# Tail cores' two streams side by side; rows scaled on GpSimd, transposed by DMA, modulated in place

## The diff under test

F and M streams of a tail core get a list of their own in which three M tiles stand beside four F tiles, from F tile 2 on. The scaled rows are made on GpSimd, all but the first pair of chunks; one DMA transpose for each 128 rows writes them into h; then VectorE applies scale and shift in place, all eight 256-column pieces. The convolution's columns start at 16 instead of 4 in `hT`. The next load of rows is issued behind the transpose and no longer behind the scaling. Head cores keep their order of steps.

```diff
+DT_BESIDE = [0, 1, 3]
...
+BESIDE = """
+me.-1.0 sl.-1.4 tf.-1.0 xd.-1.0 ev.F.0.0 ev.F.0.1 mx.-1.1 hc.0 g.0.0 ge.0.0 tf.-1.1 me.-1.1 xb.0.0 xa.0.0 v.0.0 tb.-1
+bt.-1 xb.0.1 dt.0 xd.-1.1 ms.-1 u.0.0 tp.0.0 hd.-1 vs.0.0 xa.0.1 sq.F.1 sl.0.0 tp.0.1 sl.0.1 vn.0.0 xb.0.2 xa.0.2 dq.0
+g.0.1 ue.0.0 hu.-1 tp.0.2 u.0.1 xb.0.3 ge.0.1 g.0.2 ue.0.1 dp.0 cu.0 rv.F.1 xs.F.1 xa.0.3 tp.0.3 ce.0 sl.0.2 sl.0.3
...
+    def beside(k0, m0):
+
+        for token in BESIDE:
+            kind, rest = entry(token)
+            if kind in ("sq", "rv", "xs", "tr", "ev"):
+                S, at = rest[0], rest[1] + (k0 if rest[0] == "F" else m0)
+                add(at < (nf if S == "F" else nm) and (S == "M" or at > 2), kind, S, at, *rest[2:])
+            elif kind in ("g", "ge", "u", "ue", "v", "vs", "vn", "mx", "me"):
+                add(rest[0] + m0 >= 0, kind, rest[0] + m0, *rest[1:])
+                add(token == "vn.1.0" and m0 == 0, "gt", 0)
+            else:
+                k = rest[0] + k0
+                if kind == "dt" and rest[0] in DT_BESIDE:
+                    with_dt[k] = m0 + DT_BESIDE.index(rest[0])
+                add(kind != "sl" or k > 1, kind, k, *rest[1:])
+                if kind == "ce":
+                    add(4 <= k < 10, "wl", k - 4)
+
...
+        part1(0)
+        part1(1)
+        for step in (("sq", "M", 0), ("rv", "M", 0), ("xs", "M", 0), ("tr", "M", 0, 0), ("ev", "M", 0, 0),
+                     ("tr", "M", 0, 1), ("ev", "M", 0, 1)):
+            add(True, *step)
+        for q in range((nf - 2) // 4):
+            beside(2 + 4 * q, 3 * q)
+        add(True, "sl", nf - 1, 4)
+        add(True, "me", nm - 3, 0)
+        add(True, "hl", 0)
+        with_dt[nf] = nm - 2
+        part1(nf)
+        last_of_part1(nf + 1)
     else:
...
-        if p[0] == "xs" and p != rows[-1]:
-            with_loads.append(("ld",) + rows[rows.index(p) + 1][1:])
-    return with_loads
+        if p[0] == "tr" and p[3] == 1 and ("xs",) + p[1:3] != rows[-1]:
+            with_loads.append(("ld",) + rows[rows.index(("xs",) + p[1:3]) + 1][1:])
+    return with_loads, with_dt
...
-        hT = [sb("hT0", [128, 8, 260], BF16), sb("hT1", [128, 8, 260], BF16)]
+        hT = [sb("hT0", [128, 8, C0 + 256], BF16), sb("hT1", [128, 8, C0 + 256], BF16)]
...
+                    elif kind == "tr" and step[3] < chunks(step[1], step[2]):
+                        _, S, s, j = step
+                        p = pair_no(S, s)
+                        if S == "F":
+                            if s >= 2 and j == 0:
+                                e.wait_ge(x_full, 2 * N["xb"][("xb", s - 2, 4)])
+                                e.wait_ge(halo_in, s)
+                                b_, n_ = g_use[("dt", s - 2)]
+                                e.wait_ge(g_full[b_], n_)
+                            dst, c0 = hT[s % 2], C0
+                        else:
+                            if s >= 2 and j == 0:
+                                b_, n_ = g_use[("u", s - 2, 3)]
+                                e.wait_ge(g_full[b_], n_)
+                                e.wait_ge(d_hM[s % 2], 16 * (s // 2))
+                            dst, c0 = hM[s % 2], 0
+                        e.wait_ge(xs_full, 2 * (p - 1) + j + 1)
+                        e.dma_start_transpose(out=dst[:, :, c0 + 128 * j:c0 + 128 * j + 128], in_=xs[j][:]).then_inc(d_tr[j], 16)
...
+                    elif kind == "xs" and pair_no(*step[1:]) > 1:
+                        _, S, s = step
+                        p = pair_no(S, s)
+                        e.wait_ge(rstd1, p)
+                        for j in range(chunks(S, s)):
+                            e.tensor_tensor(out=xs[j][:], in0=xin[j][:], in1=small[:, 4 + j:5 + j].to_broadcast([128, D]), op=ALU.mult
+                                            ).then_inc(xs_full, 1)
...
-                    if kind == "tr":
-                        _, S, s, h = step
-                        p = pair_no(S, s)
-                        e.wait_ge(xs_full, 2 * (p - 1) + chunks(S, s))
-                        slot = g_take(step)
-                        for j in range(chunks(S, s)):
-                            for kc in range(4):
-                                r = e.transpose(out=psGb[slot][:, kc * 256 + j * 128:kc * 256 + j * 128 + 128],
-                                                in_=xs[j][:, (4 * h + kc) * 128:(4 * h + kc + 1) * 128], identity=identB)
-                        r.then_inc(g_full[slot], 1)
-                    elif kind == "xb":
...
-                            if p > 1 and j == 0:
-
-                                key = ("tr",) + prev_pair[(S, s)] + (1,)
-                                slot, c_ = g_use[key]
-                                e.wait_ge(g_full[slot], c_)
                             if p > 1:
+                                e.wait_ge(d_tr[j], 16 * (p - 1))
                                 e.wait_ge(var1, p - 1)
...
-                    elif kind == "ev" and step[3] == 0:
-                        _, S, s, h = step
-                        slot, c_ = g_use[("tr", S, s, 0)]
-                        if pair_no(S, s) == 1:
...
-                                r = e.activation(out=dst[:, kc, c0:c0 + 256], in_=psGb[slot][:, kc * 256:(kc + 1) * 256],
-                                                 func=AF.Identity, scale=gm[:, kc, 0:1], bias=modfm[:, kc, 0:1])
-                        r.then_inc(g_free[slot], 1)
...
-                        norm_scale(step)
                         if pair_no(*step[1:]) == 1:
+                            norm_scale(step)
...
-                    elif kind == "ev" and step[3] == 1:
+                    elif kind == "ev":
                         _, S, s, h = step
-                        slot, c_ = g_use[("tr", S, s, 1)]
-                        if S == "F":
-                            if s >= 2:
-                                e.wait_ge(x_full, 2 * N["xb"][("xb", s - 2, 4)])
-                                e.wait_ge(halo_in, s)
-                                b_, n_ = g_use[("dt", s - 2)]
-                                e.wait_ge(g_full[b_], n_)
-                            dst, c0 = hT[s % 2], 4
-                        else:
-                            if s >= 2:
-                                b_, n_ = g_use[("u", s - 2, 3)]
-                                e.wait_ge(g_full[b_], n_)
-                                e.wait_ge(d_hM[s % 2], 16 * (s // 2))
-                            dst, c0 = hM[s % 2], 0
-                        e.wait_ge(g_full[slot], c_)
-                        for q in range(4):
-                            kc = 4 + q
+                        p = pair_no(S, s)
+                        dst, c0 = (hT[s % 2], C0) if S == "F" else (hM[s % 2], 0)
+                        for j in range(chunks(S, s)):
+                            e.wait_ge(d_tr[j], 16 * p)
+                        for kc in range(4 * h, 4 * h + 4):
                             if (S, s) == ("M", nm):
                                 for sq in range(4):
-                                    r = e.tensor_scalar(out=dst[:, kc, sq * 32:(sq + 1) * 32],
-                                                        in0=psGb[slot][:, q * 256 + sq * 32:q * 256 + (sq + 1) * 32],
-                                                        scalar1=gm[:, kc, 1 + sq:2 + sq], scalar2=modfm[:, kc, 1 + sq:2 + sq],
-                                                        op0=ALU.mult, op1=ALU.add)
+                                    cols = dst[:, kc, sq * 32:(sq + 1) * 32]
+                                    r = e.tensor_scalar(out=cols, in0=cols, scalar1=gm[:, kc, 1 + sq:2 + sq],
+                                                        scalar2=modfm[:, kc, 1 + sq:2 + sq], op0=ALU.mult, op1=ALU.add)
                             else:
-                                r = e.tensor_scalar(out=dst[:, kc, c0:c0 + 256], in0=psGb[slot][:, q * 256:(q + 1) * 256],
-                                                    scalar1=gm[:, kc, 0:1], scalar2=modfm[:, kc, 0:1], op0=ALU.mult, op1=ALU.add)
-                        r.then_inc(g_free[slot], 1)
+                                cols = dst[:, kc, c0:c0 + 256]
+                                r = e.tensor_scalar(out=cols, in0=cols, scalar1=gm[:, kc, 0:1], scalar2=modfm[:, kc, 0:1],
+                                                    op0=ALU.mult, op1=ALU.add)
+                        r.then_inc(h_ready, 1)
```

More of the change, by code:

```diff
@@ L15 @@
 EPS = 1e-6
+C0 = 16
 FULL = 32
@@ new lines @@
+xb.1.0 g.0.3 ge.0.3 xa.1.0 xs.M.1 tr.M.1.0 ue.0.2 xd.0.0 tp.1.0 vn.0.1 ev.M.1.0 u.0.3 xb.1.1 xa.1.1 tr.M.1.1 ev.M.1.1
+ue.0.3 sq.F.2 tf.0.1 tb.0 sl.1.0 mx.0.0 xd.0.1 bt.0 tp.1.1 g.1.0 ge.1.0 me.0.0 sl.1.1 dt.1 dq.1 xb.1.2 xa.1.2 tp.1.2
+dp.1 rv.F.2 ms.0 v.1.0 hu.0 vs.1.0 xb.1.3 xa.1.3 xs.F.2 cu.1 tp.1.3 u.1.0 u.1.1 ce.1 sl.1.2 sl.1.3 xb.1.4 xa.1.4 vn.1.0
+g.1.1 ue.1.0 v.1.1 ge.1.1 tr.F.2.0 tr.F.2.1 mx.0.1 tp.1.4 ue.1.1 sl.1.4 tb.1 tf.1.0 ev.F.2.0 ev.F.2.1 bt.1 hc.2 xb.2.0
```

(179 more changed lines are left out.)

40 lines of the change are left out of this document (9 added, 31 removed).

## The computation

```python
# x_prompt (4, 8192, 1024), x_sample (32, 32, 1024); all weights of one layer
mod = silu(c) @ w_ada + b_ada
shift, scale, gate = split(mod, 3)
h = rms_norm(x, g_pre) * (1 + scale) + shift
z, xbc, dt_raw, u, v, gt = split(h @ w_in)          # 1024, 1536, 16, 1024, 1024, 1024
xs, bm, cm = split(silu(causal_conv4(xbc)))
dt = softplus(dt_raw + dt_bias)
y, state = ssd_scan(xs, dt, -exp(a_log), bm, cm, state)   # 16 heads x 64, state 128, in order of time
ssd_out = (y + d_skip * xs) * silu(z)
gmlp_out = silu(gt) * u * (tril(w_s) @ layer_norm(v) + b_s)   # in chunks of 128 positions
mix = concat(ssd_out, gmlp_out) @ w_out
out = x + gate * rms_norm(mix, g_post)
```

## Where the time went without the edit

| | |
|---|---|
| profiled execution | 1524.23 us, span of its slowest core (core 5) 1522.3 us |
| tail cores 1, 3, 5, 7, span | 1517.8, 1516.6, 1522.3, 1520.5 us |
| head cores 0, 2, 4, 6, span | 1482.6, 1483.3, 1486.5, 1486.6 us |
| TensorE, VectorE, ScalarE, GpSimd busy on core 5 | 87%, 64%, 54%, 37% |
| first matmul with the gate weights `wg` (M tile 0) | 252.1 us on core 5, 88.1 us on core 4 |
| first matmul of part 2 with `wz` | 837.7 us on core 5, 629.8 us on core 4 |
| transposes on TensorE, 128x128 | 520 on core 5, 296 on core 4 |

### Profiler output for the unedited kernel

One profiled execution on the slowest core, in us unless ns is written; L12 is line 12 of the kernel. 1 busy time (PEld: TensorE's weight loads), 2 busy tenths in 40 slices (PEclk: granted clock), 3 DMA queues, 4 the chain that ended last, 5 costly groups with the idle time before them and its releaser, 6 DMA issues.

```text
span 1522.3 us, 32285 instructions; the slowest of 8 cores (1482.6 to 1522.3 us)
## 1 busy us (share of the span) xinstructions
PE 1331.2 (87%) x11138; PEld 945.4 (62%) x11138; DVE 971.8 (64%) x2009; ACT 820.5 (54%) x1433; POOL 568.1 (37%) x436
## 2 busy tenths in 40 slices
PE   3776677999999999999798599999999999999775
PEld 1455555767777777777676456666666666666532
DVE  0155776757777777777575537766677666776533
ACT  1155665646556655665554355566655666556531
POOL 0210101222222222222211146665666656666364
PEclk9877888999999999999999879999999999999888
DMA  6996112112433444212112232221212211222012
GB/s 187 219 187 180 48 30 88 65 57 84 112 86 110 112 112 111 77 65 84 56 43 70 75 116 84 84 84 70 84 65 76 84 61 66 85 84 77 30 65 111
DMA packets 71495, 136.40 MB, mean 90 GB/s; under 512 B 9213, under 2 KB 44039, under 8 KB 71327
## 3 DMA queue, kind: packets, MB, share of 16 engines
q1 hardware_dynamic: 51935, 98.01, 18.7%
q0 software_dynamic: 19392, 36.21, 11.1%
HBM read 116.83 MB, written 34.19 MB: 99 GB/s over the span
## 4 chain that ended last, share of the span: by engine, by line
PE 57%; DVE 18%; issue 9%; ACT 7%; POOL 5%; DMA 4%; SPq 1%; DVEq 0%; ACTq 0%; POOLq 0%
PE psX L1041 14%; PE psO L1237 13%; PE psG L999 11%; DVE acc L1579 8%; PE psO L1064 4%; POOL EW L934 2%; DVE tmpo L1790 2%; DMA wx<-w_in 2%; ACT EW L1478 2%; PE psG L1110 2%; DVE xs L1509 2%; PE psG L1202 1%; ACT acc L1342 1%; DVE stats L1634 1%; POOL small L949 1%
## 5 line engine op out<-in xcount | busy, mean ns | idle before, releaser
L1579 DVE SCALAR_TENSOR_TENSOR acc<-psX,smallc,acc 128x256 f32<-128x256 f32 (+1 forms) x1008 | 408.8, 472 | 80.4 <-ACT acc L1342 80.4
L1041 PE MATMUL psX<-hT,wx 128*128 128x259 bf16 (+1 forms) x2688 | 338.4, 281 | 41.2 <-DVE acc L1579 33.0
L1041 PEld LDWEIGHTS psX<-hT,wx 128*128 128x128 bf16 x2688 | 260.7, 100 | 106.5 <-issue 51.6
L1342 ACT ACTIVATE acc<-psX,smallc 128x256 f32<-128x256 f32 (+1 forms) x336 | 182.8, 558 | 192.3 <-PE psX L1041 190.7
L934 POOL TENSOR_TENSOR EW<-EW,mCBT 128x1024 bf16<-128x1024 bf16 x58 | 122.6, 2125 | 179.1 <-ACT EW L1478 179.1
L834 POOL TENSOR_TENSOR small<-small,smallc 128x2 f32<-128x2 f32 (+1 forms) x33 | 23.0, 697 | 379.1 <-DVE small L1519 379.1
L1364 ACT ACTIVATE bufA<-acc 128x512 bf16<-128x512 f32 (+1 forms) x132 | 81.4, 620 | 79.4 <-DVE acc L1579 79.0
L999 PE MATMUL psG<-hM,wg 128*128 128x256 bf16 (+1 forms) x960 | 111.9, 270 | 11.4 <-DVE bufC L1624 10.0
L999 PE MATMUL psG<-hM,wu 128*128 128x256 bf16 (+1 forms) x960 | 111.1, 269 | 8.8 <-ACT sgt L1422 5.1
L1237 PE MATMUL psO<-wout,gC 128*128 128x512 bf16 x464 | 113.6, 389 | 4.2 <-DVE tmpo L1790 4.2
L999 PE MATMUL psG<-hT,wz 128*128 128x256 bf16 (+1 forms) x960 | 112.9, 272 | 1.4 <-ACT bufB L1433 1.1
(11 more groups left out here) (185 smaller groups left out, 2235.1 us busy)
## 6 DMA issues: line engine op xcount, KB each, us to landing
xin<-xq SPq DMA_DIRECT2D x64, 512.0 KB, 4.7
res<-xq SPq DMA_DIRECT2D x28, 512.0 KB, 4.6
yc<-res POOLq DMA_DIRECT2D x28, 512.0 KB, 4.1
ada<-w_ada SPq DMA_DIRECT2D x8, 1024.0 KB, 10.8
ht_scr<-hM SPq DMA_DIRECT2D x14, 512.0 KB, 2.9
gc_scr<-bufC SPq DMA_DIRECT2D x14, 512.0 KB, 2.6
hT<-ht_scr SPq DMA_DIRECT2D x14, 512.0 KB, 4.0
gC<-gc_scr SPq DMA_DIRECT2D x14, 512.0 KB, 3.3
```

The costliest lines, as they stand in the source:

```text
L1041: r = e.matmul(dst, lhsT=wx[:, kc, (2 * t + c) * 128:(2 * t + c + 1) * 128], rhs=hT[g % 2][:, kc, 4:132] if g == nf + nm else hT[g % 2][:, ...
L1342: e.activation(out=dst, in_=src, func=AF.Identity, scale=cw[:, i, 3:4], bias=cb[:, i:i + 1]).then_inc(acc_full, 1)
L1579: op = e.scalar_tensor_tensor(out=dst, in0=src, scalar=cw[:, i, k:k + 1], in1=dst, op0=ALU.mult, op1=ALU.add)
```

## Forecast, written ahead of the run

Tail cores set the time before; dropping to about 1450 us, they would leave the head cores to set the end: 1486.6 - 23 = 1464 us, plus 8 us queueing and 2 us between span and time, 1474 us; range 1457 to 1502 us.

## Measured

Change in run time: +4.0%.

The changed kernel takes 1586.57 us (median) against 1524.58 us: the ratio is 1.0402, 95% interval 1.0365 to 1.0438. One of the four runs of each was in a slower state of the chip and is left out of the ratio. The kernel is 4% slower where 3.3% faster was forecast.

A forecast was written before the change was run, and what follows sets the result against it.

The forecast's parts named there:

- 20 us for a slow start: Tail cores: some 20 us lost to M tiles asking for weights still loading and to a low clock at the start.
- The head cores would fall by 23 us: Head cores: transposes of 37 chunks leave TensorE, taking 23 us off 1486.6 us, to 1464 us.
- Side by side, four lone tiles leave the start: Start of tail cores: four of six lone F tiles, 28 us each, move into the dense stretch, freeing 50 us.
- 8 us were allowed for queueing behind weight loads: Head cores: 8 us added because the first transposes queue behind weight loads.
- In the dense stretch an F tile costs only its TensorE work, 15.5 us: Tail cores with both streams: an F tile costs 15.5 us instead of 28 us, saving 12.5 us each.
- the 0.81 clock of the lone tiles: Tail cores, F tiles alone: TensorE busy 34 of 50 us at clock 0.81; full clock claimed with both streams.
- The transposes leave TensorE and that frees 40 us: Tail cores: eight transposes take 0.61 us on TensorE, so 65 chunks free 40 us.
- GpSimd has room for the scaling: GpSimd gains 4 to 5 us a tile pair, within some 17 us per tile on tail, 27 us on head.
- The strongest other side: Tail cores: DMA transposes of 10 us or more make tiles wait on one buffer pair, ending near 1540 us; slower: 0.07.
- the 1450 us forecast for a tail core: Tail cores: 90 us freed, less some 20 us at the start, giving about 1450 us.

## Looking back

### Why the prediction was wrong

**The main cause.** The forecast of 1474 us took the tail cores' stretch with both streams to stay as dense with four more tiles of stream F in it, and the new way of the rows to be hidden there. Neither held. With the new order but the rows on their old way the kernel took 1555.22 us, 1.8% more than before, and the new way of the rows on top of it made it 1586.57 us, another 31 us. On core 5 the two halves show as follows. Stream M started at 156.3 us with the rows on their old way and at 198.5 us with the new one, 42 us later. In the stretch with both streams (722 us), leaving out the DMA transposes of 27 of the 33 tiles gave 683 us, and leaving out loads, squares and scaling as well gave 665 us, 58 us less. So about 100 us hang on the rows' new way, for which the forecast had only a part of its 20 us for a slow start. The rest of the miss is the new order: even without the rows the stretch stays 33 us above the 632 us that the forecast implies (610 us before, 62 us for four more tiles, 40 us off for the transposes). Exchanged for the old way in the same new order, the new way costs core 5 28 us net, 1579.1 us against 1550.8 us: the 42 us at the start, less 15 us in the stretch, which takes 737 us with the rows on their old way.

**The head cores would fall by 23 us, the transposes' TensorE time, less a slow start: right.** 1486.5 to 1469.0 us on core 4, forecast at 1472 us without the 2 us between span and time. They need one tile per 26 us (the distance of their spills of h before the change), and a path of 19 us fits under that. But they don't set the end.

**Side by side, four lone tiles leave the start: right in size for the order, not for the change.** The order alone brought the first M tile from 252.0 to 156.3 us (160 us forecast). With the changed rows it came at 198.5 us. The step that failed is the price of the first transposes: 8 us were allowed for queueing behind weight loads, on the head cores only, and one allowance of 20 us on the tail for all. The first two tiles' transposes landed 19.7 and 23.3 us after their issue, against a median of 3.1 us, and one after the other. Issuing only the first tile's earlier, ahead of half the adaLN weights, gave 17 us back (198.5 to 181.3 us); where the other 25 us down to the 156.3 us of the order alone go isn't shown.

**In the dense stretch an F tile costs only its TensorE work, 15.5 us: wrong.** This takes for granted that TensorE stays busy 96% of the time. With the order alone, four more F tiles made the stretch 127 us longer, 32 us each. TensorE was then busy for 636 of 737 us and at a clock of 0.96, against 560 of 610 us at 0.99 before:

```profile
156.00:893.00 737.00, 635.99 (x5705) 488.23 (x5704) 515.65 (x1138) 404.37 (x724) 147.88 (x156) 0.96 0.24 74
```

The places of the transposes in that run have a part in it that is not measured. The forecast read the 0.81 clock of the lone tiles as something that the dense stretch repairs; instead the clock fell there too, to 0.94 with the whole change. The Trainium skill, "TensorE: Matmul & The Clock Gate", Part 1, says that the clock is gated by how busy TensorE has been; by that rule, the trace agrees on the whole: the stretch has TensorE busy 92% of the time at a clock of 0.99 before the change, 85% at 0.94 after it, and 88% at 0.97 with the transposes left out. With all of the rows left out it is 89% at 0.96.

**The transposes leave TensorE and that frees 40 us: the work left, the time did not.** The work did leave (10,618 matmul records instead of 11,138 on the slowest core), but it came back as waits. TensorE waited 35.2 and 19.2 us in the stretch for the scale and shift that follows the DMA transposes of the two streams, and 12.1 and 17.2 us with the transposes left out. With the old order of the streams kept, the new way of the rows alone made the kernel 1656.45 us, 8.4% slower than before, although TensorE had less to do.

**GpSimd has room for the scaling: right.** Moving the scaling back to VectorE made the kernel slower, 1604.47 us against 1586.57 us. VectorE, busy for 522 us of the stretch, was the fuller queue (GpSimd 249 us). A pass took 1.89 us and not at least 2.12 us, which was read off GpSimd's pass over `vhat`.

**The strongest other side was named, with wrong numbers in it.** It had every tile of the tail wait a few us for the one pair of row buffers, but asked for transposes of 10 us or more; behind the start they take 3.1 us (median). Its sum does not close either: 33 tiles at 5 us are 165 us, which on the 1450 us forecast for a tail core gives some 1615 us and not 1540 us. And the path was never added up: load 4.7 us, squares 2.2 us, 1/rms 0.7 us, scaling 3.7 us, transpose 3.1 us, 14.4 us before any wait in two full queues, against a tile every 19 us (the forecast said 17 us). The one path followed in the timeline took 18.9 us from transpose to transpose, the average of the stretch is 22 us.

What stays open: how the 33 us of the new list split between order and the in-place scale and shift; how much of the 127 us in the run with the order alone is due to its places for the transposes; and how the 58 us of the rows split between the length of the path, the waits in the queues and GpSimd's holding up VectorE, as the runs take these out together.

### What to carry to other kernels

Before a step is moved off the busiest engine, add up the whole path of that step, queues included, and hold it against the period in which the busiest engine wants the result: the same move gained 17 us on cores with 26 us per tile, and on cores that needed a tile every 19 us it lost 28 us in the new order and 131 us in the old one. Work that is moved into a dense stretch is worth its engine time only if the stretch stays dense: here four tiles cost 32 us each, with the rows on their old way, where 15.5 us were counted. At a kernel's start, a small transfer that everything waits for belongs ahead of the large loads.
